# A two-layer diffusion backbone step: eight modulation pieces taken out of the attention core and set between the projections' weights

## The chip, the cores and the metric

The kernel runs on one core of one Trainium2 chip. The metric is the device time of one execution in microseconds (us). The five engines are TensorE (PE, its weight loads PEld), VectorE (DVE), ScalarE (ACT), GpSimd (POOL) and SyncE (SP), which here only issues DMA transfers.

## The reference: what is computed

Two layers of a backbone over 128 context tokens and 256 latent tokens, width 1024, float32. Layer 0 is attention (four differential heads A and four latent-compressed heads B), layer 1 a bidirectional Mamba-2 scan; behind each stands a mixture of experts. What the change touches is the modulation, a linear map of the conditioning vectors, whose six parts of each layer are used as shift, scale and gate:

```python
mp = jnp.split(silu_ctx @ mod_w[l] + mod_b[l], 6, axis=-1)
ms = jnp.split((silu_c @ mod_w[l] + mod_b[l])[:, None, :], 6, axis=-1)
hp = modulate(xp, norm1_g[l], mp[0], mp[1])          # before the mixer
...
xp = xp + mp[2] * out_p
hp = modulate(xp, norm2_g[l], mp[3], mp[4])          # before the experts
xp = xp + mp[5] * grouped_moe(hp, ...)
```

`mod_w` of a layer is 1024 x 6144, 25 MB in float32, and both layers' maps depend on nothing but the conditioning: they can be multiplied at any time before they are needed.

## The kernel before

**Modulation.** The 6144 columns of a layer are three sets of 2048. A set has eight pieces of 128 rows x 2048 columns, 1 MB each. A piece is four matmuls of 512 columns (`mod_piece`, L2115) that add into one PSUM bank, `MOD_BANK`. After a set's eighth piece ACT copies the bank to `modrow` (`mod_rows`, L897), PE transposes it (`turn_mod`, L2128) and DVE adds the bias (`add_mod`). The names are (layer, set, piece). Set (0, 0) is made before the projections. Set (0, 1) is made during them, out of the stream: five pieces (`LATE_EARLY`) each behind a weight, three in a row after the first value job. Set (0, 2), the scale and the gate of the first layer's experts, and the three sets of layer 1 are 32 pieces in the attention core.

**The stream.** The projections' weights and the stream's modulation pieces go through `raw`, three slots of 1 MB. SP issues the loads in the order of `STREAM`; `load(pos)` first waits until the slot's previous holder, position pos - 3, is done with: a weight that is split into a high and a low part when POOL has written its low part (`lo_done`), a weight that is used as it is when its last job is done, a modulation piece when PE has multiplied it (`mod_used`). A split weight then takes an ACT cast (`split`, L881: `whi`) and four POOL subtractions (L736: `wlo`), and after that PE multiplies it three times (L2091 to L2093).

**Order on the engines.** All orders are written out by hand. ACT's queue in this stretch is: the cast of ak23, the four inverse roots of the B queries (jobs N_bq0 to 3, L909 and L912), the cast of va_lo, the copies of ak0 and ak1 out of PSUM, the cast of va_hi, the copies of ak2 and ak3, the roots of the keys (N_bk, N_ak), the value copies. A job takes the PSUM banks 0 to 5 in turn, and PE opens a bank only after the engine that reads the former job there has reported it (`bank_taken`): ak0 has the bank of N_bq0, which ACT's second root instruction frees.

**The core.** 24 units (A heads, then B heads, each with query tiles t = 0, 1, 2; t = 0 has 128 keys and 128 queries, the others 384 keys). In unit u PE multiplies the scores S(u) (L2297 or L2303 and L2304), transposes the weights of unit u - 2 (L2314), multiplies the values of unit u - 3 (L2330) and then the pieces of `PIECES_AT[u]`: 32 pieces over 24 units, two in every third unit. DVE takes the maxima (L1603), ACT the exponentials (L1060), DVE scales (L1615 to L1628), ACT copies the transposed weights (L1071). The core's pieces are loaded by SP into the six slots of `modw`, which lie over `whi` and `wlo`: the first two after job ak3, the rest after va2 and then each when the piece six earlier is used. The turns come at u = 6, 12, 18 and after the last unit.

**Around it.** POOL writes 1.5 MB to `y_rows` (`fill_results`, L791) after ak01's low part. ACT issues four stores (L1046 to L1049) behind the last value copy. After the core come the output projections wo0 to wo7.

## Time and profile before

| | |
|---|---|
| three runs | 1168.4, 1172.69, 1171.13 us; median 1171.13 |
| profiled execution, its own time | 1168.29 us |
| its span, first to last instruction | 1166.4 us |
| PE, DVE, ACT, POOL busy | 91%, 58%, 55%, 27% |
| mean granted TensorE clock | 0.969 |
| moved by DMA | 266.71 MB, 229 GB/s over the span |

PE is busy for nine tenths of the span, but the stages have different limits, and PE's busy time counts a matmul's modelled end, so that start to start is the better measure of its work. Times in rows are from the start of the span. A stretch view gives the stretch, its length, the busy time of PE, PEld, DVE, ACT and POOL with their instructions, the mean granted clock, the DMA engines' busy share and GB/s. The page gives the whole; what the change is worth is read from the stretch between 100 and 280 us.

### The profile page before, as it was taken

To read this page: it belongs to the slowest core of one execution; us is meant where nothing else is said; L and a number is where in the kernel's file an instruction comes from. 1 tells how busy PE (TensorE), PEld (TensorE's weight loads), DVE (VectorE), ACT (ScalarE), POOL (GpSimd) and SP (SyncE) were. 2 spreads that over 40 slices of the span, in tenths; PEclk is the share of its full clock that TensorE was granted. 3 is DMA by queue.
4 is the path that set the end of the run, shared out by engine and by line. 5 is a ranking of instruction groups with operands and counts; after the bars stand their busy time and mean duration, and the time that the engine had idled before them with its cause. 6 is when DMAs were issued, how large, how long until landed. Compare 5 with 4: busy or idle time off the path is not lost.

```text
span 1166.4 us, 16830 instructions
## 1 busy us (share of the span) xinstructions
PE 1056.7 (91%) x5726; PEld 827.6 (71%) x5726; DVE 672.9 (58%) x1123; ACT 643.9 (55%) x1152; POOL 317.9 (27%) x269
## 2 busy tenths in 40 slices
PE   5899998999899999998799999968767989999997
PEld 1685753447766788886599999957656975788885
DVE  1532763434346999995566630077666134798994
ACT  2614433436235878885565543398765324588880
POOL 0520910003102000002436565366655610200000
PEclk9899999999998999999899999988988999899999
DMA  9643527992149999985323333576550303999983
GB/s 385 227 187 144 198 108 306 423 421 101 72 146 354 411 410 411 411 357 216 118 76 109 133 121 109 171 191 187 154 140 10 144 1 136 381 412 409 411 319 126
DMA packets 86366, 266.71 MB, mean 229 GB/s; under 512 B 7328, under 2 KB 39584, under 8 KB 73248
## 3 DMA queue, kind: packets, MB, share of 16 engines
q1 hardware_dynamic: 78496, 243.30, 55.5%
q0 software_dynamic: 2880, 12.58, 2.9%
q10 hardware_dynamic: 4928, 10.01, 2.4%
q8 instruction: 37, 0.61, 0.2%
q14 instruction: 25, 0.20, 0.1%
HBM read 245.68 MB, written 15.47 MB: 224 GB/s over the span
## 4 chain that ended last, share of the span: by engine, by line
PE 68%; DMA 12%; ACT 8%; DVE 6%; issue 3%; POOL 3%; SPq 1%; ACTq 0%; POOLq 0%; DVEq 0%
PE bank L2091 16%; PE bank L2093 16%; PE bank L2092 16%; DMA modw<-wide_mods 4%; PE bank L2115 3%; PE bank L2375 2%; POOL wlo L736 2%; PE bank L2177 2%; ACT seg L1332 2%; DMA h_blk<-h_rows,tok_of 2%; PE bank L2636 2%; DMA rowb<-acs_rows 2%; ACT whi L881 2%; DMA modb<-modb 1%; PE bank L2350 1%
## 5 line engine op out<-in xcount | busy, mean ns | idle before, releaser
L736 POOL TENSOR_TENSOR wlo<-raw,whi 128x512 fp32r<-128x512 f32 x156 | 206.0, 1351 | 264.0 <-ACT whi L881 258.2
L2091 PE MATMUL bank<-hhi,whi 128*128 128x384 f32 (+1 forms) x504 | 175.8, 349 | 13.8 <-DVE hlo L1451 10.3
L2092 PE MATMUL bank<-hlo,whi 128*128 128x384 f32 (+1 forms) x504 | 172.2, 342 | 0.0
L2093 PE MATMUL bank<-hhi,wlo 128*128 128x384 f32 (+1 forms) x504 | 171.9, 341 | 0.0
L1829 DVE TENSOR_TENSOR wlo<-raw_more,whi 128x1024 fp32r<-128x1024 f32 x108 | 129.1, 1221 | 17.0 <-ACT whi L1144 15.3
L1829 DVE TENSOR_TENSOR wlo<-raw,whi 128x1024 fp32r<-128x1024 f32 x108 | 128.0, 1218 | 8.9 <-ACT whi L1144 6.5
L1144 ACT CAST whi<-raw_more 128x1024 fp32r<-128x1024 f32 x108 | 111.5, 1049 | 31.5 <-PE bank L2093 26.4
L1144 ACT CAST whi<-raw 128x1024 fp32r<-128x1024 f32 x108 | 111.3, 1053 | 21.5 <-DMA raw<-experts 10.2
L2091 PE MATMUL bank<-whi,blk_hi 128*128 128x512 f32 x288 | 115.1, 400 | 0.0
L2092 PE MATMUL bank<-wlo,blk_hi 128*128 128x512 f32 x288 | 113.8, 395 | 0.0
L2093 PE MATMUL bank<-whi,blk_lo 128*128 128x512 f32 x288 | 113.8, 395 | 0.0
L2091 PEld LDWEIGHTS bank<-hhi,whi 128*128 128x128 f32 (+1 forms) x504 | 95.0, 188 | 24.3 <-issue 11.4
L765 POOL DMA_INDIRECT y_tok<-y_rows,slot_of x6 | 5.6, 936 | 336.9 <-POOLq L762 335.7
L2092 PEld LDWEIGHTS bank<-hlo,whi 128*128 128x128 f32 (+1 forms) x504 | 95.2, 189 | 0.6 <-issue 0.5
L2093 PEld LDWEIGHTS bank<-hhi,wlo 128*128 128x128 f32 (+1 forms) x504 | 95.1, 189 | 0.5
L881 ACT CAST whi<-raw 128x2048 fp32r<-128x2048 f32 x40 | 75.7, 1903 | 35.6 <-PE bank L2093 23.1
L1669 DVE SCALAR_TENSOR_TENSOR x<-bank,mod,x 128x128 f32<-128x128 f32 x96 | 34.4, 412 | 65.8 <-PE bank L2093 40.4
L2093 PEld LDWEIGHTS bank<-whi,blk_lo 128*128 128x128 f32 x288 | 54.1, 188 | 13.1
L2091 PEld LDWEIGHTS bank<-whi,blk_hi 128*128 128x128 f32 x288 | 54.1, 188 | 12.9
L2092 PEld LDWEIGHTS bank<-wlo,blk_hi 128*128 128x128 f32 x288 | 54.1, 188 | 12.8
L2091 PE MATMUL bank<-whi,ht_hi 128*128 128x512 f32 x144 | 59.3, 412 | 0.9 <-DVE ht_lo L1841 0.9
L1332 ACT ACTIVATE seg<-seg,dts 128x128 f32<-128x128 f32 x192 | 57.9, 395 | 0.0
(353 smaller groups left out, 1978.4 us busy)
## 6 DMA issues: line engine op xcount, KB each, us to landing
raw<-stream SPq DMA_DIRECT2D x56, 1024.0 KB, 4.8
raw<-experts SPq DMA_DIRECT2D x108, 512.0 KB, 10.6
raw_more<-experts SPq DMA_DIRECT2D x108, 512.0 KB, 10.6
modw<-wide_mods SPq DMA_DIRECT2D x37, 1024.0 KB, 13.3
rowb<-acs_rows SPq DMA_DIRECT2D x48, 256.0 KB, 5.5
shared<-shared SPq DMA_DIRECT2D x6, 1024.0 KB, 5.9
h_next<-h_blk SPq DMA_DIRECT2D x9, 512.0 KB, 9.3
y_rows<-y_sb ACTq DMA_DIRECT2D x9, 512.0 KB, 6.7
```

What stands on the lines that cost most here:

```text
L736: ins = pool.tensor_tensor(wlo[:, q % SPL, w], raw[:, pos % RAW, w], whi[:, q % SPL, w].bitcast(F32), ALU.subtract)
L881: act.copy(whi[:, q % SPL, :], raw[:, pos % RAW, :]).then_inc(hi_done, 1)
L1144: act.copy(unit(whi, j), raw_unit(j)).then_inc(ls.e_hi, 1)
L1332: ins = act.activation(part, part, ACT.Exp, bias=bias3[:, t, h:h + 1], scale=1.0)
L1669: ins = dve.scalar_tensor_tensor(x[:, kc, a:e], bk(job)[:, a:e], modcol(layer, section, kc, cls), x[:, kc, a:e], ALU.mult, ALU.add)
L1829: dve.tensor_tensor(unit(wlo, j), raw_unit(j), unit(whi, j).bitcast(F32), ALU.subtract).then_inc(ls.e_lo, 1)
L2091: pe.matmul(dst, whi_, xhi_, start=first, stop=False)
L2092: pe.matmul(dst, whi_, xlo_, start=False, stop=False)
L2093: return pe.matmul(dst, wlo_, xhi_, start=False, stop=last)
L2115: ins = pe.matmul(bank[MOD_BANK][32 * grp:32 * grp + 32, :], silc[:, m_, :], w[:, grp * 512:(grp + 1) * 512], start=m_ == 0, stop=m_ == KC ...
L2177: ins = pe.matmul(dst, lhs, rhs, start=i == 0, stop=i == len(parts) - 1)
L2375: ins = pe.matmul(dst, w[:, c, kc, :], hn[:, kc, :], start=kc == 0, stop=kc == KC - 1)
```

## The change

Set (0, 2) leaves the core and joins the stream. `LATE_MODS` is now 16 pieces, ten of them (`LATE_EARLY`) each behind a weight and six after the last weight. On PE pieces 5 to 8 go behind the value job of wkv, behind the third rotation, behind ak23 and behind the key sums; 9 to 11, 12 to 14 and 15 behind the three value jobs. The core keeps 24 pieces, one a unit, and turns at u = 8 and u = 16 and after the last unit. The turn of (0, 1) moves in front of the value jobs, and that of (0, 2) to u = 1 of the core, in `TURN_BANK`, with a new ACT copy behind the four stores.

```diff
--- before.py
+++ after.py
@@ -138,9 +138,10 @@
         [("B", h, t) for h in range(HEADS) for t in range(TILES)]
 
 
-LATE_EARLY = 5
-CORE_SETS = [(0, 2), (1, 0), (1, 1), (1, 2)]
-TURN_EVERY = 6
+LATE_EARLY = 10
+CORE_SETS = [(1, 0), (1, 1), (1, 2)]
+LATE_MODS = [(0, s, m) for s in (1, 2) for m in range(8)]
+TURN_EVERY = 8
 PIECES_AT = [[CORE_SETS[p // MOD_PIECES] + (p % MOD_PIECES,) for p in range(len(CORE_SETS) * MOD_PIECES)
               if p * TURN_EVERY // MOD_PIECES == u] for u in range(len(UNITS))]
 
@@ -240,9 +241,9 @@
     for i, (kind, name, job) in enumerate(early):
         stream.append((kind, name))
         if 0 <= i - 2 < LATE_EARLY:
-            stream.append(("mod", (0, 1, i - 2)))
+            stream.append(("mod", LATE_MODS[i - 2]))
         last[name] = JOB[job]
-    stream += [("mod", (0, 1, i)) for i in range(LATE_EARLY, MOD_PIECES)]
+    stream += [("mod", name) for name in LATE_MODS[LATE_EARLY:]]
     for i in range(4):
         stream.append(("split", f"wo{i}"))
         last[f"wo{i}"] = JOB[f"wo{2 * i + 1}"]
@@ -273,7 +274,7 @@
 FIRST_MODS = [(0, 0, m) for m in range(RAW, MOD_PIECES)]
 FIRST_SLOTS = (0, 3, 1, 4, 2)
 WIDE_MODS = FIRST_MODS + CORE_MODS
-MODS = [(0, 0, m) for m in range(RAW)] + FIRST_MODS + [(0, 1, m) for m in range(MOD_PIECES)] + CORE_MODS
+MODS = [(0, 0, m) for m in range(RAW)] + FIRST_MODS + LATE_MODS + CORE_MODS
 MOD_NO = {name: i for i, name in enumerate(MODS)}
 
 
@@ -890,8 +891,8 @@
             def mod_rows(s):
 
                 act.wait_ge(mod_used, MOD_PIECES * (s + 1))
-                if s >= MOD_SETS:
-                    finished(act, JOB[f"turn{s - MOD_SETS}"])
+                if s > MOD_SETS:
+                    finished(act, JOB[f"turn{s - MOD_SETS - 1}"])
                 elif s:
                     act.wait_ge(mod_turned, s)
                 act.copy(modrow[:, :], bank[MOD_BANK][:, :]).then_inc(modrow_ready, 1)
@@ -1032,14 +1033,13 @@
             split_to("va_hi")
             for h in range(2, 4):
                 out_of(f"ak{h}", *to_keys(k_a[:, h, :], f"ak{h}"))
+            mod_rows(1)
             for h in range(HEADS):
                 root(f"N_bk{h}", KEYS, B_DQK)
             for h in range(HEADS):
                 root(f"N_ak{h}", NTOK, DQK)
             for t, slot in enumerate((0, 2, 3)):
                 out_of(f"va{t}", (v_a[:, slot, :], b(f"va{t}", HEADS * P)))
-                if t == 0:
-                    mod_rows(1)
 
             act.wait_ge(rms_ready, 2 + len(RMS_ORDER))
             taken(act, JOB["va2"])
@@ -1047,6 +1047,7 @@
             act.dma_start(out["new_av"], v_a[:, 0, :]).then_inc(stores, 16)
             act.dma_start(out["new_ckv"], ckv[:, :, 0:NPROMPT]).then_inc(stores, 16)
             act.dma_start(out["new_kr"], kr[0:64, 0:NPROMPT]).then_inc(stores, 16)
+            mod_rows(2)
 
             for u in range(len(UNITS) + 2):
                 if u < len(UNITS):
@@ -1061,7 +1062,7 @@
                                             bias=stat[:, u % 2, i:i + 1], scale=1.0,
                                             accum_out=stat[:, u % 2, 2 + i:3 + i]), job)
                 if turned_at(u) is not None:
-                    mod_rows(MOD_SETS - 1 + turned_at(u))
+                    mod_rows(MOD_SETS + turned_at(u))
                 if u >= 2:
                     kind, h, t = UNITS[u - 2]
                     nk = NPROMPT if t == 0 else NTOK
@@ -1099,7 +1100,7 @@
                 for h in {len(UNITS): (HEADS,), len(UNITS) + 1: (HEADS + 1, HEADS + 2)}.get(u, ()):
                     act.wait_ge(o_taken, h + 1)
                     act.copy(hhi[:, h, :], o_sb[:, h, :]).then_inc(ohi_ready, 1)
-            mod_rows(MOD_SETS + len(CORE_SETS) - 2)
+            mod_rows(MOD_SETS + len(CORE_SETS) - 1)
             h = 2 * HEADS - 1
             act.wait_ge(o_done, 2 * HEADS)
             act.copy(hhi[:, h, :], bank[O_BANK + h % 2][:, 0:NTOK]).then_inc(ohi_ready, 1)
@@ -1602,6 +1603,8 @@
                         finished(dve, job)
                         ins = dve.tensor_reduce(stat[:, u % 2, i:i + 1], bk(job)[:, 0:nk], AX.X, ALU.max, negate=True)
                     ins.then_inc(nmax_ready, 1)
+                if u == 1:
+                    add_mod(0, 2)
                 if turned_at(u) is not None:
                     add_mod(*CORE_SETS[turned_at(u)])
                 if u >= 1:
@@ -1891,14 +1894,13 @@
                 for kc in range(KC):
                     residual(JOB[f"comb{layer}_{kc}"], layer, 5, kc)
 
-            dve.wait_ge(mod_ready, 2)
-            taken(dve, JOB["turn0"])
+            dve.wait_ge(mod_ready, 3)
             dve.wait_ge(rows_out, 16)
             residuals("wo", 0, 2, 1)
             moe(0)
 
 
-            for i in range(1, len(CORE_SETS)):
+            for i in range(len(CORE_SETS)):
                 taken(dve, JOB[f"turn{i}"])
             gains(2)
             inverse(2)
@@ -2183,7 +2185,7 @@
                     pe.wait_ge(tables_in, 32)
                     norm_part(0, 0, KC)
             turn_mod(0, 0)
-            late = [(0, 1, i) for i in range(MOD_PIECES)]
+            late = LATE_MODS
             pair("bqc01", [JOB["bqc0"], JOB["bqc1"]], hhi, hlo, as_ready=hlo_ready)
             pair("bqc2kr", [JOB["bqc2"], JOB["bkr"]], hhi, hlo)
             mod_piece(late[0])
@@ -2235,6 +2237,7 @@
                 for kc in range(2):
                     ins = pe.matmul(dst, ckv[:, kc, s * P:(s + 1) * P], wv[:, kc, :], start=kc == 0, stop=kc == 1)
                 ins.then_inc(jobs_done, 1)
+            mod_piece(late[5])
             for h in range(HEADS):
                 pe.wait_ge(asq_ready, 16 if h > 1 else 15)
                 a = 64 * (h % 2)
@@ -2253,13 +2256,17 @@
             rotated(1)
             pair("ak01", [JOB["ak0"], JOB["ak1"]], hhi, hlo)
             rotated(2)
+            mod_piece(late[6])
             pair("ak23", [JOB["ak2"], JOB["ak3"]], hhi, hlo)
+            mod_piece(late[7])
             for h in range(HEADS):
                 pe.wait_ge(asq_ready, 17 + h)
                 group(f"N_bk{h}", KEYS, [(ones, asq[:, (15 + h) % 6, :]), (ones[0:64, :], krsq[0:64, :])])
             for h in range(HEADS):
                 pe.wait_ge(asq_ready, 21 + h)
                 group(f"N_ak{h}", NTOK, [(block_ones, asq[:, (19 + h) % 6, 0:NTOK])])
+            turn_mod(0, 1)
+            mod_piece(late[8])
 
             split_in("va_lo")
             split_in("va_hi")
@@ -2275,10 +2282,8 @@
                 if t == 0:
                     for i in range(3, 6):
                         rotated(i)
-                    for i in range(LATE_EARLY, MOD_PIECES):
-                        mod_piece(late[i])
-                if t == 1:
-                    turn_mod(0, 1)
+                for i in ((9, 10, 11), (12, 13, 14), (15,))[t]:
+                    mod_piece(late[i])
 
 
             pe.wait_ge(roped, 6)
@@ -2303,6 +2308,8 @@
                         pe.matmul(dst, q_b[:, h, qs], k_b[:, h, k0:k1], start=True, stop=False)
                         pe.matmul(dst, q_br[r, h // 2, qs], k_br[r, h // 2, k0:k1], start=False,
                                   stop=True).then_inc(jobs_done, 1)
+                if u == 1:
+                    turn_mod(0, 2)
                 if turned_at(u) is not None:
                     turn_mod(*CORE_SETS[turned_at(u)])
                 if 2 <= u <= len(UNITS) + 1:
@@ -2322,6 +2329,8 @@
                     kind, h, t = UNITS[u - 3]
                     e = (u - 3) // TILES
                     taken(pe, JOB[f"W{u - 3}"])
+                    if t == 0 and e == 1:
+                        pe.wait_ge(mod_ready, MOD_SETS)
                     if t == 0 and e >= 2:
                         pe.wait_ge(o_taken, e - 1)
                     vals = v_a if kind == "A" else v_b
```

**The load queue.** These are SP's loads, with what each waits for; the first row here is the load of wkv, and each later row is the next position of the stream. Before:

```order
L620 DMA raw<-stream 128x2048 [waits mod_used]
L620 DMA raw<-stream 128x2048 [waits jobs_done]
L620 DMA raw<-stream 128x2048 [waits lo_done] x4
L675 DMA modw<-wide_mods 128x2048 [waits jobs_done]
L675 DMA modw<-wide_mods 128x2048
```

After the change:

```order
L621 DMA raw<-stream 128x2048 [waits mod_used]
L621 DMA raw<-stream 128x2048 [waits jobs_done]
L621 DMA raw<-stream 128x2048 [waits mod_used]
L621 DMA raw<-stream 128x2048 [waits lo_done]
L621 DMA raw<-stream 128x2048 [waits mod_used]
L621 DMA raw<-stream 128x2048 [waits lo_done]
L621 DMA raw<-stream 128x2048 [waits mod_used]
L621 DMA raw<-stream 128x2048 [waits lo_done]
L621 DMA raw<-stream 128x2048 [waits mod_used] x4
L676 DMA modw<-wide_mods 128x2048 [waits jobs_done]
```

Every other load of the stream is now a modulation piece. ak23 and va_hi, which waited for slots that were freed early, now stand behind pieces that PE has to multiply first.

**PE from the values of wkv to the first job of ak01** (L2236 and L2238 are the values, L2177 and L2179 the sums N_bq0 to 3, L2250 and L2253 the rotations, L2091 and L2093 ak0). Before:

```order
L2236 MATMUL bank0<-raw_49,ckv_78 128x512 x2
L2177 MATMUL bank1<-asq_82,kon_55 128x384 x2
L2177 MATMUL bank2<-asq_82,kon_55 128x384 x2
L2177 MATMUL bank3<-asq_82,kon_55 128x384 x2
L2177 MATMUL bank4<-asq_82,kon_55 128x384 x2
L2250 MATMUL bank5<-q_a_69,katt_68 128x512
L2250 MATMUL bank0<-q_a_69,katt_68 128x512
L2091 MATMUL bank1<-hhi_61,whi_50 128x384
```

After the change:

```order
L2238 MATMUL bank0<-raw_49,ckv_78 128x512 x2
L2117 MATMUL bank7<-raw_49,silc_66 32x512 x4
L2179 MATMUL bank1<-asq_82,kon_55 128x384 x2
L2179 MATMUL bank2<-asq_82,kon_55 128x384 x2
L2179 MATMUL bank3<-asq_82,kon_55 128x384 x2
L2179 MATMUL bank4<-asq_82,kon_55 128x384 x2
L2253 MATMUL bank5<-q_a_69,katt_68 128x512
L2253 MATMUL bank0<-q_a_69,katt_68 128x512
L2093 MATMUL bank1<-hhi_61,whi_50 128x384
```

One piece stands between the values and the sums; ak0 has bank 1, that of N_bq0, in both.

**PE in the first units of the core** (L2297 and L2302 are scores, L2314 and L2321 transposes, L2115 and L2117 pieces, L2130 the turn). Before:

```order
L2297 MATMUL bank3<-k_a_70,q_a_69 128x128
L2115 MATMUL bank7<-modw_52,silc_66 32x512 x8
L2297 MATMUL bank4<-k_a_70,q_a_69 128x384
L2297 MATMUL bank0<-k_a_70,q_a_69 128x384
L2115 MATMUL bank7<-modw_52,silc_66 32x512 x4
L2297 MATMUL bank1<-k_a_70,q_a_69 128x384
```

After the change:

```order
L2302 MATMUL bank3<-k_a_70,q_a_69 128x128
L2117 MATMUL bank7<-modw_52,silc_66 32x512 x4
L2302 MATMUL bank4<-k_a_70,q_a_69 128x384
L2302 MATMUL bank0<-k_a_70,q_a_69 128x384
L2130 MATMUL bank6<-kon_55,modrow_67 128x128 x4
L2117 MATMUL bank7<-modw_52,silc_66 32x512 x4
L2302 MATMUL bank1<-k_a_70,q_a_69 128x384
```

The first unit has one piece in place of two, and the second unit has a turn in front of its piece.

## Rows read from the trace of the kernel before

**Rows 1.** Stretches (projections' end, core): length, each engine's busy time, clock, DMA.

```profile
150.00:180.00 30.00, 30.00 (x122) 18.06 (x122) 14.99 (x26) 10.32 (x18) 4.18 (x3) 1.00 0.22 93
...
210.00:240.00 30.00, 27.64 (x188) 12.46 (x180) 13.65 (x42) 12.00 (x41) 0.00 (x0) 1.00 1.01 421
```

**Rows 2.** Waits between 178 and 268 us: total, times, longest.

```profile
PE bank L2128 <- ACT modrow L897: 4.9, 3, 2.0
PE bank L2115 <- DMA modw<-wide_mods: 4.7, 5, 1.9
```

**Rows 3.** Timeline of the core: start, duration, idle before.

```profile
181.10 0.59 ACT L949 COPY v_a<-bank 128x512 f32<-128x512 f32 x1 [5.46 <-PE bank L2093]
181.89 0.49 PE L2297 MATMUL bank<-k_a,q_a 64*128 64x128 f32 x4 [0.83 <-issue]
184.10 0.66 ACTq L1049 DMA_DIRECT2D new_kr<-kr  x1
190.11 1.53 PE L2115 MATMUL bank<-modw,silc 128*32 128x512 f32 x8 [1.90 <-DMA modw<-wide_mods]
204.64 0.63 PE L2128 MATMUL bank<-kon,modrow 128*128 128x128 f32 x4 [1.98 <-ACT modrow L897]
226.72 1.92 PE L2115 MATMUL bank<-modw,silc 128*32 128x512 f32 x16
278.18 0.42 PE L2091 MATMUL bank<-hhi,whi 128*128 128x384 f32 x1
```

**Rows 4.** Timeline of one A unit, and the copy of a set.

```profile
203.91 0.58 ACT L897 COPY modrow<-bank 128x512 f32<-128x512 f32 x1
...
211.44 0.33 PE L2314 MATMUL bank<-kon,w_sb 128*128 128x128 f32 x1
211.54 1.02 DVE L1603 TENSOR_REDUCE stat<-bank 128x1 f32<-128x384 f32 x2 [0.99 <-PE bank L2297]
213.63 0.20 ACT L1060 ACTIVATION_READ_ACCUMULATOR e_sb<-bank,stat 128x1 f32 x1
```

**Rows 5.** Granted clock beside PE's busy time, early in the core.

```profile
190.00:192.00 2.00, 1.89 (x12) 0.59 (x12) 0.38 (x1) 0.43 (x3) 0.00 (x0) 0.64 1.03 422
```

**Rows 6.** Stream loads: issue of ak23; va_lo and va_hi with landing times; all.

```profile
106.42 0.33 SPq L620 DMA_DIRECT2D raw<-stream  x1
121.05 0.90 SPq L620 DMA_DIRECT2D raw<-stream  x2
DMA to landing us min/median/max: 5.4/8.4/11.3
raw<-stream SPq DMA_DIRECT2D x56, 1024.0 KB, 4.8
```

**Rows 7.** The transfer that POOL issues at 121.5 us.

```profile
y_rows<-x POOLq DMA_DIRECT2D x1, 1536.0 KB, 13.2
```

**Rows 8.** ACT's timeline: the cast of ak23 and the root that frees ak0's bank.

```profile
121.53 1.90 ACT L881 CAST whi<-raw 128x2048 fp32r<-128x2048 f32 x1
...
123.95 0.52 ACT L912 ACTIVATE ars<-ars 128x384 f32<-128x384 f32 x1
```

**Rows 9.** PE's timeline: first rotations, third rotation, key sums.

```profile
127.47 1.98 PE L2250 MATMUL bank<-q_a,katt 128*128 128x512 f32 x4
...
137.78 1.02 PE L2250 MATMUL bank<-q_br,katt 128*128 128x512 f32 x2
147.11 1.02 PE L2177 MATMUL bank<-asq,kon 128*128 128x512 f32 x2
```

**Rows 10.** DVE's scaling of the B queries: first and last of eight.

```profile
124.51 0.69 DVE L1504 SCALAR_TENSOR_TENSOR q_b<-q_b,gq,ars 128x384 f32<-128x384 f32 x1 [18.04 <-ACT ars L912]
...
134.54 1.56 DVE L1504 SCALAR_TENSOR_TENSOR q_br<-q_br,gq,ars 64x384 f32<-64x384 f32 x1
```

**Rows 11.** POOL's timeline: the low part of ak23, and the cosines behind it.

```profile
123.52 5.89 POOL L736 TENSOR_TENSOR wlo<-raw,whi 128x512 fp32r<-128x512 f32 x4 [1.26 <-ACT whi L881]
129.38 3.17 POOL L803 TENSOR_TENSOR q_a<-q_a,katt 128x512 f32<-128x512 f32 x2
```

## The prediction

> **What bounds the kernel now.** I read the page's 40 slices first: DMA moves over 410 GB/s in few places, and one of them is the attention core. The stretch view confirms it: 421 GB/s for 30 us, and PE, though 27.64 us busy, is not gapless [rows 1]. That rate makes 2.49 us a piece of 1.05 MB. In the waits of the core I read what PE stood still for: 4.7 us for pieces of `modw` and 4.9 us for the three turns, where ACT first has to copy the set [rows 2]. The timeline gives the places: 1.90 us before the piece at 190.11, 1.98 us before the turn at 204.64 [rows 3]. So the core has two limits near one another, pieces at 2.49 us and PE's own work, and PE's work is the larger one as soon as DMA keeps up. From the end of va2 (181.1) to the first matmul of wo0 (278.2) it takes 97.1 us [rows 3]. The projections before it are another matter: there PE is busy for 30.00 us of the 30 from 150 to 180 us, at the full clock and with DMA at 93 GB/s [rows 1], and whatever is added to its queue is paid in full.
>
> **The core, term by term.**
>
> 1. Eight pieces go. Two pieces in one unit take 1.92 us [rows 3], so 0.96 each with the pipeline's overlap counted, and about 0.87 for the second of two. Eight times that is -7.0 us.
> 2. The waits for pieces go, -4.7 us [rows 2]. What is left of 97.1 us without both kinds of waits and the eight pieces is 80.5, over 24 units 3.4 us each; the A heads' units are shorter, some 2.7 us by the timeline's starts, and even there PE asks for a piece more slowly than one comes every 2.49 us. The first pieces: two are there, the third is issued with va2's end as before, and PE wants it about 7 us later.
> 3. The granted clock stands at 0.64 in 190 to 192 us [rows 5], half rate (1.2 GHz) for part of it, right after PE had stood still for 1.90 us and before that for about 1 us. The same units at 2.4 GHz take some 1.4 us less. With those waits gone: -1.4 us.
> 4. The turns. Now they cost 4.9 us of waiting. After: in unit 1 PE is ready at about 3.3 us from va2's end, and ACT first issues four stores that end at 184.76 (3.7 us from va2's end, [rows 3]) and then copies for 0.58 us [rows 4], a wait of 1.1 us. The turn at u = 8 falls on the last tile of an A head, the one at u = 16 on a middle tile of a B head; before, all fell on first tiles, whose maxima and exponentials are a third as long. In the A unit of rows 4 the scores are in at 211.44 and ACT is done with both exponentials at 213.83, and the copy's 0.58 us with its hand-overs puts PE at 214.4: 3.0 us. The B unit has one map in place of two and costs 2.1 us. Sum 6.2, so +1.3 us.
> 5. Units 2 and 3 stand closer to their exponentials: ACT's first one is put behind the new copy, and the transpose of unit 1 waits about 1.0 us for its weights (DVE 1.02 us of maxima, then scaling). The sixteenth piece of the stream takes the 0.83 us in which PE waits for va2's copy anyway [rows 3], 0.3 us over. +1.3 us.
>
> The core: -7.0 - 4.7 - 1.4 + 1.3 + 1.3 = **-10.5 us**.
>
> **The projections, term by term.** Of the eight added pieces seven lie before va2's end: 7 x 0.96 = +6.7 us, all of it on the path, since PE has no gap there. Then the load queue.
>
> The load of ak23 was issued at 106.42 [rows 6], behind an early piece, and its cast ran on ACT at 121.53 with no wait [rows 8]. Now it waits for piece 5, which PE multiplies behind the values of wkv, so it is issued at about 122.1, just behind another piece at 121.05. That is nearly the moment at which va_lo and va_hi were issued before (121.05 and 0.5 us later), and those landed 5.4 and 11.3 us later, 126.5 and 132.9 [rows 6]; a stream load alone takes 4.8 [rows 6]. The second was slow because POOL's 1.5 MB to `y_rows` went out at the same time, 13.2 us [rows 7]. I take 133.2 for ak23. The lower end is 127.5 (alone and just behind its forerunner), the upper 137 (if the next piece, queued 0.4 us behind, gets an equal share).
>
> Behind that cast, on ACT's queue, stand the four roots. Cast 1.90 us and first root 1.1 us [rows 8] give 136.2 for the freeing of N_bq0's bank, against 124.47 now. PE comes to ak0 one piece later than 129.45, where the first two rotations end [rows 9], at 130.4. **It waits 5.8 us**: a stall that the trace does not have, and the largest term. Next late is DVE: its eight scalings of the B queries wait for the roots. They took from 124.51 to 136.1 [rows 10], beside POOL, which was at the low part of ak23 and two cosines from 123.52 on [rows 11]. Both move with the cast, so DVE is slow again for the first 8 us and has the rest of its work in some 2: about 10 us. PE needs the last of them for the third rotation, which it reached 8.3 us after the first two [rows 9]: +1.5 us. ak1, ak2 and ak3 find their banks free by then.
>
> The same happens to va_hi: issued when piece 7 is used, behind ak23. From there it takes 4.8 to land, 1.9 for the cast and on POOL 5.9 [rows 11] to 6.8 for the low part, 12.6 to 13.5 us. PE has until then the four key sums of 2.1 us (two matmuls are 1.02, [rows 9]), four shorter ones of 0.7, the turn and a piece, 12.6 us. On ACT the copies of ak2 and ak3, the set's copy in its new place and two roots stand behind that cast, and the last of PE's shorter sums wants the second root's bank some 0.6 us before it is free. I take +1.0 us for both, and +0.5 for piece 14, whose load is the third in a row.
>
> The projections: +6.7 + 5.8 + 1.5 + 1.0 + 0.5 = **+15.5 us**, of which 8.8 are new waits.
>
> **The sum.** +15.5 - 10.5 = +5.0 us. Behind the core nothing changes but the numbers of banks and raw slots; I count nothing for it, since each stage opens its banks long after their last readers. The profiled execution took 1168.3 us, which gives 1173.3; it lies 2.8 us under the median of the runs. On the median the forecast is **1176 us**, 0.4% more, which is less than the 0.5% (5.9 us) that a measurement here can tell from no change.
>
> **Two rules weighed.** The order of ak23 and the piece behind it is what the upper end hangs on. The row: of two loads issued 0.5 us apart one landed at 5.4 and the other at 11.3 us, so the first did not share with the second [rows 6]. The Trainium skill (DMA: Bandwidth & Descriptors, Queues, rings and completion order) says that each DMA engine consumes a queue's descriptors in ring order and takes turns between queues; by it ak23 shares only with `y_rows` and the sum stays at 133, and the trace agrees. For the stall of 5.8 us: PE at half rate stood right behind its waits [rows 5], and the Trainium skill (TensorE: Matmul & The Clock Gate, What's actually happening) says that the throttled state is the default and activity lifts it, which speaks against a change that puts a long wait into a gapless stretch. If ak01 lost 1.4 us that way, the 1.5 us wait for the third rotation would swallow it; at any other place it is +1.4.
>
> **The rivals.**
>
> - *No stall at ak0.* If ak23 lands at 127.5, the root is done when PE comes, and -5.8 remains: 1170 us. For it: the median load takes 4.8. Against: at that very time a load took 11.3. 13%.
> - *Slower, past 0.5%.* ak23 lands late, with the piece behind it sharing. Every us of landing is a us of PE standing still, since cast and root follow without slack; from 134.1 on the change is slower by over 0.5%, and at 137 the sum is +8.8: 1180 us. Against it stands the order of rows 6, for it that the piece is queued 0.4 us behind and that a longer stall brings half rate with it. 27%.
> - *Faster, past 0.5%.* The core gains everything: no turn waits, -4.9 in place of +1.3, and no 1.3 in the first units, -18.0 in all, which against 15.5 would be 1168.6, and needs ak23 early as well to come to 1163. For it: the core's DMA bound is real. Against: ACT copies a set only after its unit's exponentials, in both kernels. 6%.
> - *As worked out*, 1176, its own range 1172 to 1180. 54%; about a quarter of that lies above +5.9 us.
>
> **The numbers.** Slower by over 0.5%: 0.27 + 0.13 = 0.40. Within 0.5%: 0.41 + 0.13 = 0.54. Faster: 0.06. The range goes from the first rival to past the second: 1169 to 1182.
>
> **What would show it.** In the profile after: the cast of ak23 on ACT at about 133 with an idle time behind DMA of some 11 us; PE idle 5 to 6 us before ak0, put down to ACT's L912; the end of va2 at 196 to 197; from there 86 to 87 us to wo0, with no or next to no wait for `modw`, a PE wait of 3 us at the turn of u = 8 and of 2 us at that of u = 16. The prediction is wrong if PE has no wait at ak0, if the core still waits for pieces, or if the difference of the spans arises behind 290 us.

## The result, and the profile after

The changed kernel takes 1183.88 us (median of 3 runs, 1183.05 to 1184.62) against 1171.13: the ratio over the runs is 1.0121, with a 95% interval of [1.0093, 1.0149] (it is not the quotient of the two medians, which is 1.0109). The forecast was 1176, range 1169 to 1182. By the medians the change costs 12.8 us, more than the forecast's range allowed, and on the side of the second rival. The profiled execution has a span of 1181.2 us, clock 0.961, against 1166.4 and 0.969.

Three marks divide the +14.8 us of the spans: the copy of va2 on ACT (181.10 before, 201.92 after: **+20.8**), from there to the first matmul of wo0 (97.1 us before; 201.92 to 295.54, 93.6 us, after: **-3.5**), and the rest (888.2 before, 885.7 after: **-2.5**). Forecast were +15.5, -10.5 and nothing.

**The projections.** What answers to [rows 6, 8 and 9]; first the DMA issues between 118 and 150 us (size, median time to landing), then ACT's, PE's and DVE's timelines around the stall. The columns of a timeline row are start, duration, engine, line, operation, and in brackets the idle time before it with its releaser.

```profile
raw<-stream SPq DMA_DIRECT2D x3, 1024.0 KB, 12.7
y_rows<-x POOLq DMA_DIRECT2D x1, 1536.0 KB, 13.0
```

```profile
135.16 1.90 ACT L882 CAST whi<-raw 128x2048 fp32r<-128x2048 f32 x1 [13.15 <-DMA raw<-stream]
...
138.13 0.70 DVE L1505 SCALAR_TENSOR_TENSOR q_b<-q_b,gq,ars 128x384 f32<-128x384 f32 x1 [31.33 <-ACT ars L913]
...
138.24 0.66 PE L2093 MATMUL bank<-hhi,whi 128*128 128x384 f32 x1 [7.21 <-ACT ars L913]
```

The load of ak23 is the second of the three, issued at about 122.4. The cast waits for it until 135.16, the first root's second half comes 2.4 us later, and PE stands still for 7.21 us before ak0. The step is the one that the prediction described, 1.4 us longer. PE's timeline from the third rotation on:

```profile
148.06 1.02 PE L2253 MATMUL bank<-q_br,katt 128*128 128x512 f32 x2
149.01 1.07 PE L2117 MATMUL bank<-raw,silc 128*32 128x512 f32 x8
158.67 1.06 PE L2117 MATMUL bank<-raw,silc 128*32 128x512 f32 x8
159.67 1.12 PE L2179 MATMUL bank<-asq,kon 128*128 128x512 f32 x2
...
172.10 0.91 PE L2179 MATMUL bank<-asq,katt 128*128 128x384 f32 x2 [1.78 <-DVE asq L1574]
...
195.02 1.07 PE L2117 MATMUL bank<-raw,silc 128*32 128x512 f32 x8 [1.80 <-DMA raw<-stream]
```

There are two small new waits, 1.78 us in the last key sum and 1.80 us at piece 14, where 1.0 and 0.5 were forecast. And a piece set between two other jobs costs more than 0.96 us here: from the third rotation to the point where the key sums could begin PE took 9.33 us before (137.78 to 147.11, [rows 9]) and 10.61 with one piece more (148.06 to 158.67), 1.28 for it, although the piece itself takes 0.99 from its start to the next job's. The wait for DVE at the third rotation that was forecast is absent.

**The core.** What answers to [rows 3]: its start, on ACT and then on PE.

```profile
201.92 0.58 ACT L950 COPY v_a<-bank 128x512 f32<-128x512 f32 x1 [9.94 <-PE bank L2095]
202.59 0.64 ACTq L1046 DMA_DIRECT2D new_ak<-k_a  x1
...
204.96 0.64 ACTq L1049 DMA_DIRECT2D new_kr<-kr  x1
205.70 0.58 ACT L898 COPY modrow<-bank 128x512 f32<-128x512 f32 x1 [3.19 <-issue]
```

```profile
206.43 1.93 PE L2117 MATMUL bank<-modw,silc 128*32 128x512 f32 x8 [3.13 <-ACT modrow L898]
208.29 1.65 PE L2302 MATMUL bank<-k_a,q_a 64*128 64x384 f32 x4
...
216.28 0.52 PE L2321 MATMUL bank<-kon,w_sb 128*128 128x128 f32 x3 [0.90 <-DVE w_sb L1628]
...
232.93 0.83 PE L2130 MATMUL bank<-kon,modrow 128*128 128x128 f32 x4 [2.94 <-ACT modrow L898]
...
260.92 1.09 PE L2130 MATMUL bank<-kon,modrow 128*128 128x128 f32 x4 [1.92 <-ACT modrow L898]
```

PE waits 3.13 us before its first core piece, and the forecast had no such wait. Set (0, 2) lies in `MOD_BANK` until ACT has copied it, the first piece of (1, 0) overwrites that bank, and the copy stands behind the four stores. Then come the two turns, 2.94 and 1.92 us; the forecast had 3.0 and 2.1. The row at 216.28 is the wait of unit 1's transposes for their weights, forecast at 1.0. The list of waits in the core (engine, line, releaser: total, times, longest) has no wait for `modw`, where before there were 4.7 us [rows 2]:

```profile
PE bank L2130 <- ACT modrow L898: 5.3, 3, 2.9
PE bank L2117 <- ACT modrow L898: 3.1, 1, 3.1
PE bank L2321 <- DVE w_sb L1628: 1.1, 2, 0.9
```

Behind each of the three waits, and behind the stall at ak0, the granted clock is low. Stretches: length, busy time of PE, PEld, DVE, ACT and POOL, clock, DMA share, GB/s.

```profile
138.00:141.00 3.00, 2.76 (x9) 2.79 (x10) 2.87 (x3) 2.66 (x6) 3.00 (x3) 0.50 0.00 0
206.00:212.60 6.60, 6.17 (x24) 1.65 (x24) 2.08 (x7) 2.23 (x9) 0.00 (x0) 0.50 1.03 422
233.00:236.60 3.60, 3.60 (x19) 2.16 (x19) 1.46 (x5) 0.27 (x1) 0.00 (x0) 0.53 0.59 250
260.00:264.00 4.00, 3.08 (x11) 2.51 (x12) 1.02 (x4) 1.25 (x4) 0.00 (x0) 0.57 0.48 197
```

0.50 is half rate, 1.2 GHz: the piece at 206.43 takes 1.93 us and the one in full-clock stretches 1.06. The kernel before had one such place in its core, shorter [rows 5].

### The profile page after: what moved, and what is told of

The parts are those of the page before. It is cut to its first block, busy times and chain, and to the rows that moved or that the text cites. A ratio compares the mean times of both kernels' runs of the same rounds, so it can differ in the third digit from the quotient of the medians.

```text
span 1181.2 us, 16830 instructions
## 1 busy us (share of the span) xinstructions
PE 1065.3 (90%) x5726; PEld 833.3 (71%) x5726; DVE 676.4 (57%) x1123; ACT 644.0 (55%) x1152; POOL 315.0 (27%) x269
## 4 chain that ended last, share of the span: by engine, by line
PE 67%; DMA 10%; DVE 7%; ACT 7%; issue 4%; POOL 3%; SPq 1%; ACTq 0%; POOLq 0%; DVEq 0%
PE bank L2093 16%; PE bank L2094 15%; PE bank L2095 15%; PE bank L2117 3%; DMA raw<-stream 3%; POOL wlo L737 2%; PE bank L2384 2%; DMA rowb<-acs_rows 2%; DMA h_blk<-h_rows,tok_of 2%; ACT whi L882 2%; PE bank L2645 1%; ACT seg L1333 1%; DMA modb<-modb 1%; PE bank L2359 1%; PE bank L2139 1%
## 5 line engine op out<-in xcount | busy, mean ns | idle before, releaser
L737 POOL TENSOR_TENSOR wlo<-raw,whi 128x512 fp32r<-128x512 f32 x156 | 202.9, 1332 | 291.7 <-ACT whi L882 285.9
L2093 PE MATMUL bank<-hhi,whi 128*128 128x384 f32 (+1 forms) x504 | 176.6, 350 | 20.5 <-DVE hlo L1452 9.8
L2093 PEld LDWEIGHTS bank<-hhi,whi 128*128 128x128 f32 (+1 forms) x504 | 95.9, 190 | 31.9 <-issue 19.7
L2093 PE MATMUL bank<-whi,blk_hi 128*128 128x512 f32 x288 | 115.1, 400 | 0.0
L2093 PEld LDWEIGHTS bank<-whi,blk_hi 128*128 128x128 f32 x288 | 54.1, 188 | 12.9
L2094 PEld LDWEIGHTS bank<-wlo,blk_hi 128*128 128x128 f32 x288 | 54.1, 188 | 12.8
L2093 PE MATMUL bank<-whi,ht_hi 128*128 128x512 f32 x144 | 59.2, 411 | 1.1 <-DVE ht_lo L1844 1.1
## 6 DMA issues: line engine op xcount, KB each, us to landing
raw<-experts SPq DMA_DIRECT2D x108, 512.0 KB, 11.3
```

The source lines that it names most:

```text
L737: ins = pool.tensor_tensor(wlo[:, q % SPL, w], raw[:, pos % RAW, w], whi[:, q % SPL, w].bitcast(F32), ALU.subtract)
L2093: pe.matmul(dst, whi_, xhi_, start=first, stop=False)
L2094: pe.matmul(dst, whi_, xlo_, start=False, stop=False)
```

## The experiments

Each ratio is against the kernel before, measured beside it on the same chip. First come five that take one suspected cause each.

**Two pieces moved in the kernel before.** The kernel before, with pieces 5 and 6 of its own set (0, 1) in the places that the change gives them, and nothing added:

```diff
-LATE_EARLY = 5
+LATE_EARLY = 7
...
+            mod_piece(late[5])
             for h in range(HEADS):
                 pe.wait_ge(asq_ready, 16 if h > 1 else 15)
...
             rotated(2)
+            mod_piece(late[6])
```

> The kernel before, with only this moved: two of its own three late pieces of set (0, 1) go behind the weights (piece 5 behind wkv, piece 6 behind ak01), so that ak23's load stands behind piece 5 as in the changed kernel. No piece is added anywhere. Theory Q (the load queue is what costs): ak23 lands 12 to 13 us after about 122 us, ACT's roots are late, PE idles about 7 us before ak0, and the kernel is 7 to 10 us slower than before, 1178 to 1181. Rival W (what costs is the PE work put into a gapless stretch): nothing is added, so the time is that of before within 1 us.

Measured: 1180.68 us, 1.0093 [1.0072, 1.0114]. Timelines of ACT and PE:

```profile
134.00 1.90 ACT L881 CAST whi<-raw 128x2048 fp32r<-128x2048 f32 x1 [11.85 <-DMA raw<-stream]
```

```profile
137.08 0.66 PE L2091 MATMUL bank<-hhi,whi 128*128 128x384 f32 x1 [5.91 <-ACT ars L912]
148.66 1.13 PE L2251 MATMUL bank<-q_br,katt 128*128 128x512 f32 x2 [1.56 <-DVE q_br L1504]
```

va2's copy comes at 191.55, 10.45 us later than before, and the core is as long as before (97.0 us). The same 32 pieces, the same core, and three quarters of the loss: a load queued behind a piece that PE multiplies later is enough.

**The order of the loads.** The changed kernel, with ak23's load ahead of the piece it had been queued behind. The table of who stands behind whom is written out, and PE's pieces 5 to 7 move one place on:

```diff
-        if 0 <= i - 2 < LATE_EARLY:
-            stream.append(("mod", LATE_MODS[i - 2]))
+        if name in BEHIND:
+            stream.append(("mod", LATE_MODS[BEHIND.index(name)]))
...
-LATE_EARLY = 10
+BEHIND = ["kv01", "aq01", "aq23", "wq012", "wq345", "ak23", "va_lo"]
...
-            mod_piece(late[5])
             for h in range(HEADS):
                 pe.wait_ge(asq_ready, 16 if h > 1 else 15)
...
             rotated(2)
-            mod_piece(late[6])
+            mod_piece(late[5])
             pair("ak23", [JOB["ak2"], JOB["ak3"]], hhi, hlo)
+            mod_piece(late[6])
             mod_piece(late[7])
```

> The changed kernel with another order of the stream: all 16 pieces stay in the projections, but ak01 and ak23 follow wkv directly, so that ak23's load is issued at about 106 us again; pieces 5, 6 and 7 stand behind ak23, va_lo and va_hi in the stream and behind the third rotation and ak23 on PE. Theory Q: the wait of 7.2 us before ak0, the half-rate stretch behind it (1.3) and most of the 1.8 us at the key sums go, 9 to 11 us faster than the changed kernel, 1173 to 1175. Rival W: PE's work in the stretch is the same, so no more than 2 us are gained, 1182 or more.

Measured: 1173.81 us, 1.0037 [1.0019, 1.0056]. On ACT the cast of ak23 no longer waits:

```profile
121.94 1.90 ACT L882 CAST whi<-raw 128x2048 fp32r<-128x2048 f32 x1
```

va2's copy is at 190.84, 11.1 us earlier than in the changed kernel. That also prices the pieces: against the kernel before, va2 is 9.7 us later with seven more pieces and one remaining wait of 1.79 us at piece 14, so some 1.1 us a piece.

**The fill of `y_rows` later.** The changed kernel, with POOL's 1.5 MB behind its last cosines in place of behind ak01's low part:

```diff
             low_to("ak01")
-            pool.wait_ge(x_in, 16)
-            fill_results(0)
...
             for i in range(3, 6):
                 cosines(i)
+            pool.wait_ge(x_in, 16)
+            fill_results(0)
```

> The changed kernel with POOL's 1.5 MB transfer to y_rows issued behind the last cosines, not behind ak01's low part. It leaves the load queue as it is and takes the second transfer away that ran beside ak23's load. Theory F (ak23 lands late because it shares with y_rows): it lands 5 to 7.5 us after its issue at 122.4, the wait before ak0 shrinks from 7.2 to 0 to 2 us, 5 to 8 us faster, 1176 to 1179. Rival P (it lands late because the piece queued right behind it shares): it still takes 9 us or more, less than 4 us gained.

Measured: 1183.81 us, 1.0114 [1.0091, 1.0137]. ACT's cast, then PE:

```profile
130.15 1.90 ACT L882 CAST whi<-raw 128x2048 fp32r<-128x2048 f32 x1 [8.00 <-DMA raw<-stream]
```

```profile
133.23 0.42 PE L2093 MATMUL bank<-hhi,whi 128*128 128x384 f32 x1 [2.06 <-ACT ars L913]
...
190.91 1.79 PE L2117 MATMUL bank<-raw,silc 128*32 128x512 f32 x8 [3.73 <-DMA raw<-stream]
194.71 1.94 PE L2117 MATMUL bank<-raw,silc 128*32 128x512 f32 x8 [2.01 <-DMA raw<-stream]
```

The cast comes 5.0 us earlier, and ak23 lands 7.5 us after its issue, at the edge of theory F; rival P, sharing with the piece behind, falls. The three loads of the queue land one after the other: at 126.3, 130.1 and 132.6 us here, and at 127.5, 135.1 and 137.4 us with the fill beside them. The piece behind ak23 lands 2.5 and 2.3 us after it, about what a piece takes at the core's full rate (2.49 us), so it can have had next to no share before.

The time is not better, against both theory and rival. The fill now runs beside the loads of pieces 12 to 14: PE waits 3.73 and 2.01 us there, where the changed kernel has one wait of 1.80, and the granted clock is 0.51 between 191 and 198 us, where the changed kernel has none below 1.00. PE is 5.2 us ahead of the changed kernel at piece 8 (168.20 against 173.38) and 1.2 us behind it at va2's copy (203.11 against 201.92). The Trainium skill (DMA: Bandwidth & Descriptors, Queues, rings and completion order) says that a DMA engine takes turns between the queues that have work for it; the two places in which a load lands later beside the fill (12.7 against 7.5 us here, and the waits of 3.73 and 2.01 us) agree.

**The first copy of the core.** The changed kernel, with `mod_rows(2)` ahead of the four stores:

```diff
+            mod_rows(2)
             act.wait_ge(rms_ready, 2 + len(RMS_ORDER))
             taken(act, JOB["va2"])
...
             act.dma_start(out["new_kr"], kr[0:64, 0:NPROMPT]).then_inc(stores, 16)
-            mod_rows(2)
```

> The changed kernel with one edit on ACT: the copy of set (0, 2) out of its PSUM bank stands in front of the four stores, not behind them. Theory C (PE's first core piece waits for that copy, and the clock falls to half rate behind the wait): the PE wait of 3.1 us before the first piece shrinks to below 1 us and the half-rate stretch of 6.8 us behind it is gone or shorter; 4 to 6 us faster, 1178 to 1180. Rival S (PE would in any case wait for the exponentials, which stand behind the stores): the wait moves to the transposes of unit 2 and the gain is below 2 us.

Measured: 1185.61 us, 1.0128 [1.0103, 1.0154]: nothing gained. The wait at the first piece falls to 0.4 us, and at the turn of u = 8 it is 8.27 us. ACT's timeline says why, and the issues of 202 to 206 us with their landing times say whose fault it is:

```profile
228.88 0.48 ACT L1078 COPY o_sb<-bank 128x384 f32<-128x384 f32 x1 [8.59 <-DMA new_kr<-kr]
```

```profile
new_ckv<-ckv ACTq DMA_DIRECT2D x1, 128.0 KB, 22.2
new_kr<-kr ACTq DMA_DIRECT2D x1, 32.0 KB, 23.8
```

ACT waits at u = 6 until the stores have landed, because `o_sb` lies over `ckv` and `kr`. In the changed kernel the same wait is 1.92 us. A second bound stood right behind the one that was removed. That is neither theory C's gain nor rival S's place, the transposes of unit 2. The last two stores take 22 to 24 us for 0.16 MB beside the core's pieces at over 400 GB/s.

**Matmuls in PE's waits.** The changed kernel with matmuls of 128x512 that nothing reads: three ahead of the first core piece, three and two ahead of the turns. They are work beyond the reference's.

```diff
+            def filler(dst, n):
+                for _ in range(n):
+                    pe.matmul(dst[:, :], k("ident"), k_a[:, 0, :], start=True, stop=True)
...
                 if turned_at(u) is not None:
+                    filler(opened(JOB[f"turn{turned_at(u)}"]), 3 if kind == "A" else 2)
                     turn_mod(*CORE_SETS[turned_at(u)])
...
+                if u == 0:
+                    filler(bank[TURN_BANK], 3)
```

> The changed kernel, with matmuls put into PE's waits of the core whose results nothing reads: three of 128x512 (some 2.4 us at full clock, by the pieces' rows) ahead of the first core piece, where PE now waits 3.1 us, three ahead of the turn at u = 8 (2.9 us of waiting) and two ahead of that at u = 16 (1.9 us). Nothing that PE waited for comes earlier by it. Theory H: the stretches of half rate behind those three waits (205.9, 233.2 and 260.5 us) come from PE's standing still and cost some 3.0 + 1.8 + 1.5 = 6.3 us; with PE kept busy they go, the core takes 87 to 88 us in place of 93.6, and the time is 1177 to 1179. Rival N: the low clock has nothing to do with the waits, or other waits grow by what the clock gives back, since ACT and DVE set the pace; then the time stays within 2 us of 1183.9. If the clock stays low with PE busy there, H is refuted in its first part; if it rises and the core gets no shorter, in its second.

Measured: 1180.93 us, 1.0103 [1.0068, 1.0138]; the core is 203.16 to 292.44, 89.3 us against 93.6. Stretches of this kernel:

```profile
206.00:212.60 6.60, 6.28 (x37) 1.90 (x39) 2.58 (x9) 2.53 (x9) 0.00 (x0) 1.00 1.01 412
227.00:240.00 13.00, 11.00 (x71) 5.30 (x67) 6.12 (x20) 6.05 (x21) 0.00 (x0) 1.00 1.00 405
255.00:264.00 9.00, 8.99 (x43) 3.86 (x35) 1.89 (x6) 2.19 (x6) 0.00 (x0) 1.00 0.67 245
```

The three low stretches are gone. The fillers at u = 8 wait 2.0 us themselves, for their bank, so that the turn begins 5.6 us after the start of its unit's scores (227.35 to 232.94) in place of 3.9 (229.08 to 232.93), 1.7 more; the core is 4.3 us shorter all the same, which makes the half rate worth 6.0 us. That is the size expected (6.3); the core missed its 87 to 88 by that bank, and the time its 1177 to 1179. Rival N falls in both parts. The Trainium skill (TensorE: Matmul & The Clock Gate, What's actually happening) has activity lifting a throttle that is otherwise on; this run agrees, since only activity was added and the clock stayed at 1.00.

The next five build up a version that has the change and none of its side effects.

**Stores early.** e2_copy_first, with the stores spread over the value jobs, where ACT is idle and the queues are not full:

```diff
+            act.wait_ge(rms_ready, 2)
+            taken(act, JOB["bkr"])
+            act.dma_start(out["new_ckv"], ckv[:, :, 0:NPROMPT]).then_inc(kv_out, 16)
+            act.dma_start(out["new_kr"], kr[0:64, 0:NPROMPT]).then_inc(kv_out, 16)
+            out_of("va0", (v_a[:, 0, :], b("va0", HEADS * P)))
+            taken(act, JOB["va0"])
+            act.dma_start(out["new_av"], v_a[:, 0, :]).then_inc(stores, 16)
+            out_of("va1", (v_a[:, 2, :], b("va1", HEADS * P)))
+            act.wait_ge(rms_ready, 2 + len(RMS_ORDER))
+            act.dma_start(out["new_ak"], k_a[:, :, 0:NPROMPT]).then_inc(stores, 16)
+            out_of("va2", (v_a[:, 3, :], b("va2", HEADS * P)))
...
                         if e == 1:
-                            act.wait_ge(stores, 64)
+                            act.wait_ge(kv_out, 32)
+                        if e == 4:
+                            act.wait_ge(stores, 32)
```

> The changed kernel, with the copy of set (0, 2) ahead of the loop as in e2_copy_first, and the four stores of the new keys and values issued earlier: new_ckv and new_kr behind the last root of the A keys, new_av behind va0's copy, new_ak behind va1's. ACT's wait for all four, where o_sb first takes the place of ckv and kr, becomes one for these two. Theory L: in e2_copy_first the 3 us won at the core's start were lost because ACT stood at u = 6 until the stores had landed, 15 to 22 us after their issue; with that wait gone the core takes 88 to 90 us, PE waits at most 3 us at the turn of u = 8, and the time is 1177 to 1180. Rival T: the turn at u = 8 sits on the last tile of an A head and costs what it costs whatever the stores do; then the core stays at 92 to 93 and the time at 1183 to 1185.

Measured: 1180.04 us, 1.009 [1.0057, 1.0124]; the core is 202.99 to 291.00, 88.0 us. The same stores now land quickly:

```profile
new_ckv<-ckv ACTq DMA_DIRECT2D x1, 128.0 KB, 2.6
new_kr<-kr ACTq DMA_DIRECT2D x1, 32.0 KB, 2.3
```

Copy and stores together are worth the 5.6 us that the first wait (3.1, now 0.4) and the half rate behind it (2.9) cost. The copy alone is worth nothing (e2_copy_first); the stores alone were not run. The rival that the turn at u = 8 costs what it costs holds only for its 2.9 us of waiting.

**Loads and stores.** The two edits in one kernel.

> e9_stores with the order of the loads of e1_queue (the load of ak23 ahead of the piece of the fourth place, pieces one place later). Theory: the two parts lie in different stages and add up: 11 us less than e9_stores as e1_queue took 10 to 11 off the changed kernel; 1166 to 1169, under the kernel before by 0 to 0.4%. Rival: in the core of e1_queue the pieces came later than PE asked for them by up to 3 us, and with the wait at its start gone they become the bound, so that the gains overlap: 1170 to 1173.

Measured: 1168.0 us, 0.9982 [0.9961, 1.0002], core 87.9 us: they add up (12.0 us less than e9_stores), and the rival that the pieces become the bound falls (no wait for `modw`). Its premise was misread: the wait of 3.0 us in e1_queue's core is one for ACT's copy, and it has none for pieces either.

**Turns on first tiles.** The same, with the turns at u = 9 and 18:

```diff
-TURN_EVERY = 8
+TURNS = (9, 18)
+SPREAD = [(0, 9), (9, 18), (18, 24)]
```

> e10_queue_stores, with the turns at u = 9 and 18 in place of 8 and 16, on the first tiles of heads, whose exponentials are a third as long; the pieces spread over 9, 9 and 6 units. Theory M: a turn's wait for ACT's copy is 3.0 us at u = 8 and 2.0 at u = 16 because the copy stands behind long exponentials, and some 1.0 to 1.6 on a first tile, with less half rate behind it: 2 to 4 us less than e10_queue_stores, 1163 to 1166. Rival P: six units for the last eight pieces are too few (1.05 MB per 2.5 us, 3.4 us a unit, 1.33 pieces a unit = 3.3 us), so that PE waits for pieces at the end: as long as e10_queue_stores or longer.

Measured: 1168.31 us, 0.9978 [0.9962, 0.9993]: no difference to the kernel above, though the core is 85.5 us. The two turns wait 2.94 and 1.44 us; ACT is still at the exponentials of the long tile before when PE comes to the short one. So theory M was wrong about u = 9 and right about u = 18 (1.0 to 1.6 expected). The time is what rival P forecast, but not by its cause: there is no wait for pieces. The core's 2.4 us do not reach the time: the part behind it is 890.7 us in this profile and 886.7 in the one above.

**Copies ahead of the exponentials.** e10_queue_stores, with ACT's copy of a set first in its unit:

```diff
+                    if turned_at(u) is not None:
+                        mod_rows(MOD_SETS + turned_at(u))
                     act.wait_ge(nmax_ready, u + 1)
...
-                if turned_at(u) is not None:
-                    mod_rows(MOD_SETS + turned_at(u))
```

> e10_queue_stores, with ACT's copy of a set ahead of the exponentials of the unit in which PE turns it (at u = 8 and 16) in place of behind them. PE has done the set's last piece a unit before, so the copy waits for nothing. Theory: PE waits 2.9 and 1.9 us at the two turns only because the copy is queued behind exponentials, and half rate follows each wait (217.5 and 244.8 us). With the copy ahead both waits fall under 0.5 us, both low stretches go, and the core shrinks from 87.9 to some 81 to 83 us; the exponentials come 0.6 us later, in front of which ACT has slack. Time 1161 to 1164. Rival: the exponentials set the pace of the unit, what they lose PE waits for at the weights' transposes, or the pieces (2.5 us apart) become the bound; then the core stays over 85.5 and the time at 1165 to 1168.

Measured: **1161.35 us, 0.9923 [0.9896, 0.995]**: 0.8% under the kernel before, and as forecast. The core, 191.1 to 271.4 us, as a stretch:

```profile
191.10:271.40 80.30, 77.16 (x489) 37.21 (x489) 44.85 (x131) 42.43 (x129) 0.00 (x0) 1.00 0.82 331
```

80.3 us at the full clock, with 0.8 us of waiting left at the turns and 0.4 at the first piece, and none for `modw`.

**The same with the turns at u = 9 and 18.**

> e12_copies_ahead with the turns at u = 9 and 18. With the copies ahead of the exponentials it should not matter on which tile a turn falls: theory, within 1 us of e12_copies_ahead. Rival: at u = 9 and 18 the spread over 9, 9 and 6 units brings waits for pieces in the last six units; then it is 1 to 3 us longer.

Measured: 1164.28 us, 0.9949 [0.9927, 0.9972], core 83.8 us. Not within 1 us, and not for the rival's reason (no wait for pieces in the core). After a short tile PE asks for the turn sooner, while ACT's copy (217.53) is still behind the exponentials of the long tile before (216.25 to 217.49):

```profile
218.28 0.83 PE L2139 MATMUL bank<-kon,modrow 128*128 128x128 f32 x4 [1.76 <-ACT modrow L900]
```

The clock is low behind it, from 218.6 to 222 us. The place does matter, the other way round from what I had assumed: a turn is cheap behind a long tile's scores. Another 1.7 us of this profile lie in front of the core (va2 at 192.78 against 191.11): PE waits 1.99 us at piece 14 and has half rate behind it, 184 to 188 us, where e12_copies_ahead waits 1.8 us in the same code at the full clock.

**The repairs without the change.** The kernel before, 32 pieces in its core, with early stores and copies ahead:

> The kernel before (set (0, 2) still in the core, 32 pieces there) with the two repairs of the core of e12_copies_ahead: stores early, copies ahead of exponentials. What the move of the set is worth once nothing else stands in its way is the difference to e12_copies_ahead. If the core before is bound by PE and its turn waits, 4.9 us of waits and 1.4 of half rate go, and the core falls from 97.1 to some 91: 1164 to 1166. If it is bound by DMA (32 pieces of 2.5 us are 80 us, but five waits for them add to 4.7 us) the waits for modw grow in place of the turn waits and it stays at 95 to 97: 1168 to 1170. My theory, by the wait rows of the kernel before, is between: 93 to 95, 1166 to 1168, so that e12_copies_ahead is 3 to 5 us faster.

Measured: 1169.16 us, 0.9996 [0.9977, 1.0014]. Its core is 182.46 to 277.85, 95.4 us. Waits of its core:

```profile
PE bank L2122 <- DMA modw<-wide_mods: 8.2, 6, 3.3
PE bank L2135 <- ACT modrow L898: 1.1, 2, 0.8
```

The turns' 4.9 us fell to 1.1 and the waits for pieces rose from 4.7 to 8.2: in its first half, 182.5 to 228 us, the core with 32 pieces is bound by DMA (408 GB/s, DMA share 0.99), and a wait of 3.32 us for a piece stands in the second. The core is where the DMA case of the expectation had it, and my theory of 93 to 95 missed.

**The core's repairs without the loads' order.** The fourth corner:

> The changed kernel with its own order of loads and the three repairs of the core of e12_copies_ahead (copy of (0, 2) ahead of the loop, stores early, copies ahead of the exponentials). It completes the square of which the changed kernel, e1_queue (the queue alone, some 10 us off) and e12_copies_ahead (both) are the other corners. Theory: the stall at ak0 and the waits of the core lie in different stages and their prices add up: the core takes 80 to 82 us here too, and the time is 1171 to 1174, 10 to 12 over e12_copies_ahead. Rival: with late loads in the projections the pieces behind them are late as well, and the core of 80 us turns into one bound by pieces, 83 to 86 us: 1175 to 1178.

Measured: 1172.18 us, 1.0045 [1.0028, 1.0062] (the kernel before at 1167.99 on that chip). The stall at ak0 is 6.89 us, the core is 202.10 to 282.37, 80.3 us. That is the core of e12_copies_ahead, and the rival falls. At wo0 the two kernels lie 11.0 us apart (282.37 against 271.39), as expected. By the ratios it is 0.0122 of the time, 14 us, more than the 10 to 12 expected; the rest is not explained by a row.

## Why the prediction was wrong

**Projections: +20.8 for +15.5.** The main mechanism was right: "Now it waits for piece 5" holds, and e4_two_early and e1_queue show it from both sides. The terms were mis-sized.

| term | forecast | measured |
|---|---|---|
| seven pieces | 6.7 | 8.0: 9.74 in e1_queue less its wait of 1.79, a start 0.1 to 0.3 us later included |
| wait at ak0 | 5.8 | 7.2: ak23 lands at 135.1, forecast 133.2, its upper end 137 |
| third rotation | 1.5 | 0 |
| half rate behind the stall | swallowed | 1.3: ak01 takes 9.8 us; its 48 matmuls at 0.177 us are 8.5 |
| key sums | 1.0 | 1.8 |
| piece 14 | 0.5 | 1.8 |

The rows sum to 20.1; 0.7 us I can put to none. It is less than the spread of the mark: four profiles that are the same code up to there (after, e2_copy_first, e5_fillers, and e9_stores but for its stores) put va2's copy at 201.92 to 203.16. The wait, the pieces and piece 14 are each 1.3 to 1.4 us over. I took ak23's landing from that of va_hi in [rows 6], 11.3 us, because that load also ran beside the fill of `y_rows`; it took 12.7 in its new place, and no run shows why it took 1.4 more. The key sums waited, but not for the root's bank that I named: PE waited for DVE's squares, behind ACT's late copies of ak2 and ak3. The half rate came as described and did take the place of the wait for DVE: PE reached the third rotation at 148.06, when DVE had just ended. So the one took the place of the other, 1.3 for 1.5. The price of a piece was read from two pieces in a row, and four of the seven stand alone between other jobs.

**Core: -3.5 for -10.5.** Here is the failed step. Terms 1 and 2 hold: there is no wait for `modw` (-4.7), and the eight pieces are worth -7.5, nearly the -7.0 forecast. That is what is left when waits and half rate are taken off: 83.8 us of the core before and 83.7 of e13_before_both, against 77.2 of the changed kernel and 77.1 of e12_copies_ahead, which hold the stream's sixteenth piece, 0.9 us, besides. Term 4 was nearly right for the turns at u = 8 and 16 (2.94 and 1.92 for 3.0 and 2.1), but its wait of 1.1 us at u = 1 did not come, since PE had already stood for that copy a unit earlier; the turns cost 4.9 us as before, +0.0 in place of +1.3. Term 5 came as +1.0 for +1.3: 0.90 us at 216.28, and 0.1 for the sixteenth piece in the place of a wait of 0.83. Two things were missing or wrong:

- *The first piece of the core waits for ACT's new copy*, 3.1 us. The prediction followed that copy only to its reader, the turn in u = 1 ("ACT first issues four stores [...] and then copies, a wait of 1.1 us"), and not to the bank that it frees, which PE needs a unit earlier. The wait is that of the changed kernel's first core piece, and e9_stores takes it away with what follows: -5.6.
- *Term 3 had the wrong sign.* I counted -1.4 for the old stretch at half rate and gave the new waits none, though [rows 5] showed one behind a wait of 1.9 us. e5_fillers prices the three new stretches at 6.0 us: +4.6 net in place of -1.4.

With these, -7.5 - 4.7 + 4.6 + 3.1 + 0.0 + 1.0 = -3.5, which is what was measured.

**Behind the core: -2.5 for 0.** Over the profiles of both kernels and the twelve others the part from wo0 on is 884.8 (e5_fillers) to 891.4 us (e4_two_early), with no relation to what was edited in front of it that I can see. The -2.5 is within that spread. What makes the spread stays open.

**The rivals.** "Slower, past 0.5%" is what happened, and half of its conditions: ak23 was late (135.1), past the 134.1 from which it decides, though not by sharing with the piece behind, which landed 2.3 us after it; a longer stall did bring half rate. It was priced at 1180, without the core's two errors of 3.1 and 6.0 us. "Faster" needed no turn waits and an early ak23 and was priced at 1163; e12_copies_ahead has both, by further edits, and takes 1161.

What the move of the set is worth by itself can now be said: e12_copies_ahead against e13_before_both, 0.9923 to 0.9996, some 8.5 us, of which 6.5 are there at wo0 (271.39 against 277.85). The change relieves a core whose first half 32 pieces keep bound by DMA (95.4 against 80.3 us), and pays 8.7 us for it in front (va2 at 191.11 against 182.46, a mark that itself varies by some 1.3 us between profiles). As written, it also paid 11 us in the load queue, and 13 us (93.6 against 80.3) in waits for ACT and the clock behind them.

## What to carry to other kernels

In a transfer queue with few slots an insertion can delay everything behind it: before a piece is put between two loads, ask when its slot comes free, and give the next load a place ahead of it if that is later. Follow a moved copy to both ends, who reads what it writes and who waits for what it frees. And a wait of 2 to 3 us on PE can have a second price in the clock behind it, here 2 us on average, so that removing the wait can give back more than its length; when a fix gains nothing, look for the next wait on the same queue before dropping it.

## What the runs showed of the hardware

- Four stores of 0.67 MB in all take 15 to 24 us to land beside a core that loads at over 400 GB/s, and 2.1 to 4.4 us when they are issued over the value jobs. 32 KB took 23.8 us in the one and 2.3 in the other.
- Half rate follows waits, but not all of them, and the length of the wait does not decide it: 1.76 (e14_ahead_turns), 1.90 (with 0.96 before it), 1.92, 2.94 and 3.13 us of standing still were followed by a clock of 0.50, while the turn at 204.64 in the kernel before waited 1.98 us, e5_fillers 2.00 and e13_before_both 3.32 us (250.15 to 253.47) at the full clock. These runs do not show what tells them apart.
- Loads issued within 1.5 us of each other on SP's queue landed one after the other: 126.3, 130.1 and 132.6 us in e3_fill_later, 127.5, 135.1 and 137.4 us in the changed kernel. The second of them cost ACT 5.0 us more of waiting with the 1.5 MB of `y_rows` beside it.
- Filling PE's three waits with matmuls that nothing reads kept the clock at 1.00 and made the core 4.3 us shorter, though the edit brings nothing that PE waited for earlier (e5_fillers).
